# A weight ring of eight halves in the second layer of a hybrid decoder step, and new orders on the engines around it

**Profiler page.** How to read it: one execution, slowest core, us unless ns; L and a number is a source line. 1 busy time by engine, 2 the same in 40 slices (tenths; PEclk the granted TensorE clock), 3 DMA queues, 4 the chain that set the end, 5 groups by cost and what they waited for, 6 DMA issues and landing times.

```text
span 908.0 us, 17998 instructions; the slowest of 8 cores (896.6 to 908.0 us)
## 1 busy us (share of the span) xinstructions
PE 862.8 (95%) x6680; PEld 767.6 (85%) x6680; DVE 498.6 (55%) x882; ACT 385.6 (42%) x738; POOL 52.5 (6%) x94
## 2 busy tenths in 40 slices
PE   8779999998999998898999999999999988999997
PEld 6775885896799675577989999999999768999997
DVE  5799877799521575642576766444493622310005
ACT  3634424434632564556565555333274334110004
POOL 1000101002001403000010000000001010000000
PEclk9989999999999999999999999999999999999999
DMA  8931233204033216908435455555445056888773
GB/s 249 293 117 42 88 127 95 94 1 177 1 106 120 115 53 182 159 16 289 122 135 208 165 187 185 185 170 175 151 164 208 22 198 210 281 284 285 285 281 118
DMA packets 32899, 143.96 MB, mean 159 GB/s; under 512 B 4036, under 2 KB 16716, under 8 KB 18612
## 3 DMA queue, kind: packets, MB, share of 16 engines
q1 hardware_dynamic: 29056, 123.28, 40.5%
q0 software_dynamic: 3472, 19.36, 6.1%
q10 hardware_dynamic: 288, 0.18, 0.1%
HBM read 137.63 MB, written 12.37 MB: 165 GB/s over the span
## 4 chain that ended last, share of the span: by engine, by line
PE 75%; DVE 11%; issue 5%; DMA 5%; ACT 3%; SPq 1%; DVEq 0%; POOL 0%; ACTq 0%; POOLq 0%
PE psum L1361 8%; PE psum L1388 7%; DMA ring<-in_wall 5%; PE psum L803 4%; PE psum L1381 3%; PE psum L1377 3%; PE psum L1376 3%; PE psum L1315 3%; PE psum L1316 3%; PE psum L1318 3%; PE psum L810 3%; PE psum L920 3%; PE psum L913 3%; PE psum L916 3%; PE psum L1030 2%
## 5 line engine op out<-in xcount | busy, mean ns | idle before, releaser
L2192 DVE TENSOR_TENSOR ring_lo<-ring,w_hi_ring 128x2048 fp32r<-128x2048 f32 x38 | 87.0, 2292 | 71.1 <-ACT w_hi_ring L1501 70.6
L1501 ACT ACTIVATE w_hi_ring<-ring 128x2048 fp32r<-128x2048 f32 x38 | 72.5, 1910 | 26.9 <-DMA ring<-in_wall 26.9
L1361 PE MATMUL psum<-region_bm,ring 128*128 128x136 f32 x640 | 76.6, 283 | 3.1 <-ACT region_bm L1771 3.1
L1361 PEld LDWEIGHTS psum<-region_bm,ring 128*128 128x128 f32 x640 | 76.1, 193 | 3.5 <-issue 3.5
L1315 PE MATMUL psum<-x_parts,w_hi_ring 128*128 128x264 f32 x288 | 72.5, 288 | 1.9 <-DVE ring_lo L2192 1.9
L1316 PE MATMUL psum<-x_parts,ring_lo 128*128 128x264 f32 x288 | 71.8, 284 | 0.0
L1376 PE MATMUL psum<-hid_parts,w_hi_ring 128*128 128x264 f32 x256 | 63.0, 285 | 0.0
L1377 PE MATMUL psum<-hid_parts,ring_lo 128*128 128x264 f32 x256 | 63.0, 284 | 0.0
L1388 PE MATMUL psum<-region_h,ring 128*128 128x136 f32 x512 | 59.5, 279 | 0.0
L1388 PEld LDWEIGHTS psum<-region_h,ring 128*128 128x128 f32 x512 | 59.4, 190 | 0.0
L1315 PEld LDWEIGHTS psum<-x_parts,w_hi_ring 128*128 128x128 f32 x288 | 54.2, 188 | 2.6 <-issue 2.5
(11 more groups left out here) (497 smaller groups left out, 1956.5 us busy)
## 6 DMA issues: line engine op xcount, KB each, us to landing
ring<-in_wall SPq DMA_DIRECT2D x107, 1024.0 KB, 6.1
out_kept_a<-in_cache_a POOLq DMA_DIRECT2D x1, 4064.0 KB, 12.5
region_h<-in_xT SPq DMA_DIRECT2D x3, 1024.0 KB, 20.7
s_ca<-region_ca POOLq DMA_DIRECT2D x1, 2304.0 KB, 7.2
region_h<-in_kt_seen POOLq DMA_DIRECT2D x1, 2304.0 KB, 14.1
region_ca<-in_v_seen POOLq DMA_DIRECT2D x1, 2304.0 KB, 12.6
ring<-s_k SPq DMA_DIRECT2D x16, 128.0 KB, 6.4
ring<-s_ca SPq DMA_DIRECT2D x4, 512.0 KB, 9.2
```

The costliest lines, as they stand in the source:

```text
L1361: mm = pe.matmul(outs[m][:, 0:OWN], W[m][:, k, cols_of(m % 2)], X[:, k, 0:OWN], start=k == 0, stop=k == KC - 1)
L1501: act.activation(high_part(h), ring[:, (h % RING) * HALF:(h % RING + 1) * HALF], ACT.Copy).then_inc(w_hi.by(h), 1)
L2192: dve.tensor_tensor(W_LO[:, h % RING], whole, high_part(h).bitcast(F32), ALU.subtract).then_inc(w_lo.by(h), 1)
```

**Timings so far.**

| what | value |
|---|---|
| time, median of 3 runs | 912.9 us (912.06 to 985.75) |
| the profiled execution | 909.57 us |
| its span, slowest core | 908.0 us (cores 896.6 to 908.0) |
| TensorE busy | 862.8 us, 95% of the span, 6,680 matmuls |
| VectorE busy | 498.6 us, 55% |
| ScalarE busy | 385.6 us, 42% |
| GpSimd busy | 52.5 us, 6% |
| the chain that ended last | TensorE 75%, VectorE 11%, issue 5%, DMA 5%, ScalarE 3% |
| DMA moved | 143.96 MB, mean 159 GB/s |

**Reference program.**

```python
for i in range(2):
    h = rmsnorm(x, g_pre_mix[i])
    if i == 0:
        z = h @ w_in_ab                                   # 3 groups of q, k, v, and u
        o, m, l = zip(*[dilated_attn(q[g], k[g], v[g], win, dil) for g, (win, dil) in enumerate(DILATED)])
        w = exp(m - max(m)); out_a = sum(w * o) / sum(w * l)
        y, h_last = s5_scan(u, ...)                       # complex diagonal, 32 groups of 16 channels, 64 states
        zb = gelu(y); out_b = zb * sigmoid(zb @ w_glu + b_glu)
        mix = concat(out_a, out_b) @ w_out_ab
    else:
        q, k, v = split(h @ w_in_c)                       # 16 query heads, 4 key/value heads
        mix = sink_attn(q, k, v, window=128) @ w_out_c
    x = x + rmsnorm(mix, g_post_mix[i])
    x = x + rmsnorm(square(relu(rmsnorm(x, g_pre_ffn[i]) @ w_ff1[i])) @ w_ff2[i], g_post_ffn[i])
    x = x + (p[i] @ w_ple[i]) * sigmoid(rmsnorm(x, g_ple[i]) @ w_ple_gate[i])
```

**Modification.** In the second layer, from the first query weights (`qca`) on, the ring has eight slots: four more lie over regions of the first layer. Their first loads wait until the first layer's `down` units are done. The cached values go to another region, and their load is issued before the last weighing unit instead of behind it. The order of units changes in four places: the mean squares of the chunks among the query units, with the work of ScalarE and VectorE for it ahead of part of the S5 tables; the turns of the first layer's attention, ahead of the scores of their step; the first four output units of the first layer; and the keys, scores and turns of the second layer. The split units of `u` and of the value weights wait for each half of the high part by itself, and ScalarE splits the value weights at another point of its list. The buffer `xu_parts` lies at another offset, and pieces of the S5 tables on VectorE are interleaved differently with the low parts of `u`.

```diff
+DEEP_FROM = HALF_AT["qca"][0]
+
+
+def slot(h):
+
+    if h < DEEP_FROM:
+        return h % RING
+    n = (h - DEEP_FROM) % (2 * RING)
+    return RING + n if n < RING else h % RING
+
+
+def last_in_slot(h):
+
+    n = RING if h < DEEP_FROM else 2 * RING
+    return None if h < RING or DEEP_FROM <= h < DEEP_FROM + RING else h - n
...
-ORDER_C = """qc0 qc1 qc2 qc3 kc0 kc1 sc0 sc1 sc2 sc3 kc2 qc4 qc5 tc0 tc1 sc4 sc5 tc2 tc3 qc6 qc7 sc6 sc7 kc3 scc
-tc4 tc5 vt0 vt1 oc0 oc1 stc tc6 tc7 oc2 soc sotc oc3"""
-TAKEN_C = """ex0 ex1 ex2 ex3 tc0 tc1 tc2 tc3 ex4 ex5 ex6 ex7 tc4 tc5 vt0 vt1 exs oc0 oc1 stc tc6 tc7 oc2 soc oc3"""
-SOFTENED_C = """qc0 qc1 qc2 qc3 kc0 kc1 ms0 ms1 nm0 ms2 nm1 ms3 nm2 kc2 qc4 nm3 qc5 ms4 ms5 nm4 qc6 nm5 qc7 ms6 ms7 nm6 kc3 nm7 mss nms"""
+ORDER_C = """qc0 qc1 qc2 qc3 kc0 sc0 sc1 sc2 sc3 kc1 kc2 tc0 tc1 qc4 qc5 tc2 sc4 sc5 kc3 tc3 qc6 qc7 sc6 sc7
+tc4 tc5 scc vt0 vt1 oc0 oc1 tc6 tc7 stc oc2 soc sotc oc3"""
+TAKEN_C = """ex0 ex1 ex2 ex3 tc0 tc1 tc2 ex4 ex5 tc3 ex6 ex7 tc4 tc5 vt0 vt1 exs oc0 oc1 tc6 tc7 stc oc2 soc oc3"""
+SOFTENED_C = """qc0 qc1 qc2 qc3 kc0 ms0 ms1 nm0 ms2 nm1 ms3 nm2 kc1 nm3 kc2 qc4 qc5 ms4 ms5 nm4 kc3 nm5 qc6 qc7 ms6 ms7 nm6 mss nm7 nms"""
...
     for i in range(PAIRS + LAG + 1):
+        if 0 <= i - LAG < PAIRS:
+            order += [("turn", 2 * (i - LAG) + par) for par in range(2)]
         if i < PAIRS:
             order.append(("scores", i))
-        if 0 <= i - LAG < PAIRS:
-            order += [("turn", 2 * (i - LAG) + par) for par in range(2)]
         if i > LAG:
             order.append(("weigh", i - LAG - 1))
...
+            ring_more = parts.enter_context(nc.sbuf_tensor("ring_more", [P, RING * HALF], F32))
...
-        V_SEEN = tiles(region_ca[:, :], 9)
+        V_SEEN = [tiles(region_ub[:, :], 8)[:, b] for b in range(8)] + [region_k0[:, 0:512]]
...
+        def in_ring(h):
+
+            where = (ring if slot(h) < RING else ring_more), slot(h) % RING * HALF
+            return where[0][:, where[1]:where[1] + HALF]
...
+                if h < DEEP_FROM + RING and h >= DEEP_FROM:
+                    sp.wait_ge(made.sem, made.at(("down", 0, KC - 1)))
+                    return
+                before = user[last_in_slot(h)]
+                if before[:4] == "down" and HALF_AT[before][0] == last_in_slot(h):
                     sp.wait_ge(half_done.sem, half_done.at((int(before[4]), int(before[6]))))
...
-                at, n = (h % RING) * HALF, HALF // 2 if user[h][:3] == "ple" else HALF
-                sp.dma_start(ring[:, at:at + n], a["wall"][h][:, 0:n]).then_inc(w_in[h % RING], 16)
+                n = HALF // 2 if user[h][:3] == "ple" else HALF
+                sp.dma_start(in_ring(h)[:, 0:n], a["wall"][h][:, 0:n]).then_inc(w_in[slot(h)], 16)
...
+            pool.dma_start(region_ub[:, :], a["v_seen"][:, 0:4096]).then_inc(vs_in, 16)
+            pool.dma_start(V_SEEN[8], a["v_seen"][:, 4096:]).then_inc(vs_in, 16)
             pool.wait_ge(made.sem, made.at(("o", 7)))
-            pool.dma_start(region_ca[:, :], a["v_seen"]).then_inc(vs_in, 16)
...
+                    if g == 2 and half == 1:
+                        chunk_ms("c1")
                     for m in range(4):
+                        if g == half == 1 and m == 2:
+                            chunk_ms("c0")
...
-                if g == 1:
-                    chunk_ms("c0")
                 for m in range(4):
                     for k in range(KC):
                         if m == 0:
                             pe.wait_ge(w_lo0.sem, w_lo0.at(HALF_AT[f"q{g}"][k // 4]))
                         mm = pe.matmul(outs[m], WL[k][:, cols_of(m)], XQH[:, k, :], start=False, stop=k == KC - 1)
                     mm.then_inc(made.by(("q", g, m)), 1)
-                chunk_ms(f"c{g}")
-
-
+
+
+            chunk_ms("c2")
...
-            pe.wait_ge(w_hi.sem, w_hi.at(HALF_AT["u"][1]))
...
+                    if k % 4 == 0:
+                        pe.wait_ge(w_hi.sem, w_hi.at(HALF_AT[block][k // 4]))
...
-            first_split_units("out", "mix", False)
+            outs = [begin("out", 0, m)[:, 0:NW] for m in range(4)]
+            for b in range(2):
+                WH, WL = split_weights(f"out0.{b}")
+                for k in range(4):
+                    pe.wait_ge(xh_made.sem, xh_made.at(("mix", k)))
+                    pe.wait_ge(xl_made.sem, xl_made.at(("mix", k)))
+                    for m in (2 * b, 2 * b + 1):
+                        pe.matmul(outs[m], WH[:, k, cols_of(m % 2)], XH[:, k, :], start=k == 0, stop=False)
+                        pe.matmul(outs[m], WL[:, k, cols_of(m % 2)], XH[:, k, :], start=False, stop=False)
+                        pe.matmul(outs[m], WH[:, k, cols_of(m % 2)], XL[:, k, :], start=False, stop=False)
+            W = [split_weights(f"out0.{m // 2}") for m in range(4)]
+            for k in range(4, KC):
+                pe.wait_ge(xh_made.sem, xh_made.at(("mix", k)))
+                for m in range(4):
+                    WH, WL = W[m]
+                    pe.matmul(outs[m], WH[:, k, cols_of(m % 2)], XH[:, k, :], start=False, stop=False)
+                    pe.matmul(outs[m], WL[:, k, cols_of(m % 2)], XH[:, k, :], start=False, stop=False)
+            for k in range(4, KC):
+                pe.wait_ge(xl_made.sem, xl_made.at(("mix", k)))
+                for m in range(4):
+                    mm = pe.matmul(outs[m], W[m][0][:, k, cols_of(m % 2)], XL[:, k, :], start=False, stop=k == KC - 1)
+                    if k == KC - 1:
+                        mm.then_inc(made.by(("out", 0, m)), 1)
...
+            split_early("q2")
+            queries(1)
+            act.wait_ge(q0_taken.sem, q0_taken.all)
+            root_chunk(2, "c1")
+            square_chunk(3, "c2")
...
-            split_early("q2")
-            queries(1)
-            act.wait_ge(q0_taken.sem, q0_taken.all)
-            root_chunk(2, "c1")
-            square_chunk(3, "c2")
             queries(2)
             root_chunk(3, "c2")
...
+            act.wait_ge(scan_done, 1)
+            split_to(HALF_AT["v1"][0])
             act.wait_ge(utw_made, 1)
             v1_high(V1_WHOLE)
-            act.wait_ge(hp_copied, 1)
...
-            split_to(HALF_AT["out0.0"][0])
             out = ready("so")
             act.activation(so, out[:, 0:P], ACT.Copy).then_inc(so_taken, 1)
-            split_to(HALF_AT["out0.1"][0])
+            split_to(HALF_AT["out0.0"][0])
             act.wait_ge(sot_taken, 1)
             mix_hi(range(4))
+            split_to(HALF_AT["out0.1"][0])
...
+            for h in HALF_AT["q2"]:
+                split_lo_early(h)
+            normalise(2, "c1")
+            sum_chunk("c2")
...
+            normalise(3, "c2")
...
-            normalise(2, "c1")
-            sum_chunk("c2")
             dve.tensor_tensor(x1, spread(BB[:, 0], 8), power(PR, 8), ALU.mult)
             tt(x2, spread(BB[:, 1], 8), power(PI_, 8), ALU.mult)
             tt(BT4[:, 0], x1, x2, ALU.subtract)
-            normalise(3, "c2")
-            dve.tensor_tensor(x1, spread(BB[:, 0], 8), power(PI_, 8), ALU.mult)
-            tt(x2, spread(BB[:, 1], 8), power(PR, 8), ALU.mult)
-            dve.tensor_tensor(BT4[:, 1], x1, x2, ALU.add).then_inc(bt_made, 1)
-            dve.wait_ge(bt_made, 1)
...
+            tt(x1, spread(BB[:, 0], 8), power(PI_, 8), ALU.mult)
+            u_low(2)
+            tt(x2, spread(BB[:, 1], 8), power(PR, 8), ALU.mult)
+            u_low(3)
+            dve.tensor_tensor(BT4[:, 1], x1, x2, ALU.add).then_inc(bt_made, 1)
+            dve.wait_ge(bt_made, 1)
...
-                else:
-                    dve.wait_ge(made.sem, made.at(("k", 1, 3, K1_CHUNKS - 1)))
-                    dve.tensor_copy(UTW, UT[:, :, N_BLK - Y_BLKS + 1:UT_COLS]).then_inc(utw_made, 1)
...
+            dve.wait_ge(made.sem, made.at(("k", 1, 3, K1_CHUNKS - 1)))
+            dve.tensor_copy(UTW, UT[:, :, N_BLK - Y_BLKS + 1:UT_COLS]).then_inc(utw_made, 1)
```

More of the change, by code:

```diff
@@ L280, in build @@
         with ExitStack() as parts:
+            parts.enter_context(nc.sbuf_tensor("before_ring_more", [P, starts["q"]], F32))
+            ring_more = parts.enter_context(nc.sbuf_tensor("ring_more", [P, RING * HALF], F32))
+        with ExitStack() as parts:
             pos = 0
@@ L285, in build @@
             w_even = part("w_even", starts["bm"], 2 * HALF)
-            xu_parts = part("xu_parts", starts["bm"] + 2 * HALF, 4 * KC * P)
+            xu_parts = part("xu_parts", starts["bm"] + 4160, 4 * KC * P)
             w_odd = part("w_odd", starts["ub"], 2 * HALF)
@@ L419, in bank @@
             return psum[:, number[unit] % N_BANKS, :]
-        w_in = [sem(f"w_in{r}") for r in range(RING)]
+        w_in = [sem(f"w_in{r}") for r in range(2 * RING)]
         const_in, ident_in, ssm_in, bc_in, h0_in = sem("const_in"), sem("ident_in"), sem("ssm_in"), sem("bc_in"), sem("h0_in")
@@ L547, in loaded @@
         def loaded(h):
-            return w_in[h % RING], 16 * sum(1 for x in range(h % RING, h + 1, RING) if x not in TABLE_HALVES)
```

(35 more changed lines are left out.)

**After the run.** New time over old: 0.9927, so faster.

| what | before | after |
|---|---|---|
| time, median of 12 runs each, compared side by side | 912.38 us | 904.21 us |
| profiled execution; its span on the slowest core | 909.57; 908.0 us | 901.78; 900.2 us |
| spans of the eight cores | 896.6 to 908.0 us | 893.3 to 900.2 us |
| TensorE busy | 862.8 us | 860.3 us |

The ratio is 0.9927 with a 95% interval of 0.9911 to 0.9942 (the two medians alone give 0.9910): 0.7 to 0.9% faster, clear of the noise and within 2%. The time lies in the predicted range of 892 to 911 us. In some runs the cores of one die had a lower granted clock and the time was some per cent longer; the ratios leave them out, and for the first two and the last two experiments, which were compared on one chip where all runs but one of the kernel before (912.28 us) were of that kind, only the other runs are given, without a ratio.

A forecast was written before the change was run, and what follows sets the result against it. TensorE was taken to bound the kernel, busy 862.8 of 908.0 us. Terms of 3.5 + 4 + 1.5 + 1.5 + 0.5 = 11 us off 912.9 us gave 902 us, range 892 to 911 us.

The forecast's parts named there:

- Attention: First layer's attention, 5.9 us idle: turns ahead of the scores and early cached values save 1.5 us.
- Value weights: First split value unit: waiting for one half at a time removes about 1.5 of 2.9 us.
- The start: Start, 13.1 us idle: earlier chunk sums and normalisation, mean-square matmuls spread among the query units, save 4 us.
- the rival that the prediction named for the slower side: VectorE's postponed S5 tables delay kernel matmuls 20 us, giving 922 us; chance 0.03 of slower by over 2%.
- The second layer: Around its attention's end, 7.2 us idle: early ring loads remove a 2.0 us wait, new order hides others; 3.5 us.
- the deeper ring gains nothing in the MLP: Second layer's MLP: TensorE busy 62.76 of 64.00 us, so a deeper ring gains almost nothing.
- The output units: First output units, reordered: they add 0.5 us at most.

The follow-up runs named there:

- the first two: Against the changed kernel: first layer's attention turns back behind the scores, 907.42 us; ScalarE's value-weight split and VectorE's copy put back late, 903.3 to 904.89 us.
- the last two experiments: Against the changed kernel: ring of four with the new second-layer list, 903.87 to 905.0 us; old second-layer list with the ring of eight, 898.9 and 899.9 us.

**Why the prediction was right in its sum and wrong in most of its terms.**

The prediction was 902 us by a sum of 11 us saved; 904.21 us was measured, 8.2 us less than before. In what follows a stretch is the time between two matmuls that both kernels have, and where no core is named its number is the median of the eight cores. The main cause is in the first layer, not in the deeper ring of weight buffers. The turns ahead of the scores shorten the attention by 4.2 us (100.3 to 96.1 us), and an earlier split of the value weights on ScalarE shortens their stretch by 3.9 us (43.0 to 39.1 us). With the turns alone put back behind the scores, the attention takes 100.3 to 101.5 us again on cores 0 to 3 of that kernel. On the slowest core of each profile the two give 3.9 and 2.4 of 7.8 us.

**Attention, predicted 1.5 us, measured 4.2 us.** The prediction gave 1.5 us to the turns ahead of the scores and to an earlier load of the cached values. The place was right; the size was not, since the prediction took a quarter of the 5.9 us idle there without naming the chain. The cached values have no part in it: with them early and the turns put back, the stretch is as long as before. VectorE adds the masks to the scores in four buffers, each of which the transposes (the turns) of two pairs back must have read; the code waits for them. Before, those transposes were queued behind the scores that needed the buffers emptied. VectorE on core 3 before (start, duration, line, and its idle time in brackets):

```profile
346.38 0.59 DVE L2246 TENSOR_SCALAR region_ut<-region_ut,stat 128x704 f32<-128x704 f32 x1
351.96 0.56 DVE L2235 TENSOR_TENSOR region_ut<-psum,region_ca 128x384 f32<-128x384 f32 x1 [5.00 <-PE psum L1079]
...
359.84 0.56 DVE L2235 TENSOR_TENSOR region_ut<-psum,region_ca 128x384 f32<-128x384 f32 x1 [2.54 <-PE psum L1079]
```

It waited for line 1079, the last of the transposes, while TensorE behind it waited for the banks that VectorE had yet to read:

```profile
352.52 0.43 PE L1079 MATMUL psum<-ident,region_ut 128*64 128x128 f32 x2
355.29 1.23 PE L953 MATMUL psum<-region_k,region_ca 64*128 64x384 f32 x4 [2.33 <-DVE region_ut L2235]
...
357.75 1.12 PE L1073 MATMUL psum<-ident,region_ut 128*128 128x128 f32 x4
```

After, on core 5, the same wait of VectorE ends with the scores themselves (line 983), and the scores at 348.16 us come with no wait:

```profile
349.53 0.56 DVE L2286 TENSOR_TENSOR region_ut<-psum,region_ca 128x384 f32<-128x384 f32 x1 [5.03 <-PE psum L983]
```

```profile
346.99 0.66 PE L1102 MATMUL psum<-ident,region_ut 128*128 128x128 f32 x4
...
348.16 0.92 PE L983 MATMUL psum<-region_k,region_ca 64*128 64x384 f32 x4
```

The Trainium skill says on the page "PSUM — Partial Sum Buffer", in "Engine vs sequencer instructions", that matmuls start and complete in program order. By that, the transposes at 357.75 us could not pass the scores that waited 2.33 us. The trace agrees: their input, the buffer normalised at 346.38 us, was ready at 346.97 us (346.38 + 0.59).

**Value weights, predicted 1.5 us, measured 3.9 us, by another step.** The prediction gave the saving to TensorE's wait for one half of the value weights at a time, where before it waited 2.9 us for both. With the early split kept and TensorE waiting for both halves, the stretch still took 39.1 us and the kernel 902.77 us. What counts is that ScalarE no longer waits for the stores of the scan's state before it splits the weights into high and low parts. ScalarE before, on core 3, and after, on core 5:

```profile
216.30 3.71 ACT L1501 ACTIVATE xu_parts<-ring 128x2048 fp32r<-128x2048 f32 x2 [2.85 <-DVE st_o L2186]
```

```profile
211.78 1.91 ACT L1552 ACTIVATE xu_parts<-ring 128x2048 fp32r<-128x2048 f32 x1 [1.94 <-DVE region_bm L2219]
...
215.55 1.90 ACT L1552 ACTIVATE xu_parts<-ring 128x2048 fp32r<-128x2048 f32 x1
```

Both halves were ready 2.6 us earlier (220.01 and 217.45 us), which is when TensorE arrives. With the split late again and the wait by halves the stretch took 40.4 us, so the halves are worth 2.6 us there, but nothing once the split is early. The idle time that they removed, 2.93 - 1.56 = 1.37 us, is close to the 1.5 us predicted. The rest is clock: before, the stretch took 43.1 us on five cores, which ran below full clock behind the wait, and 41.5 us on the three that did not. The Trainium skill says on the page "Perfetto Trace Analysis", in "Optimizing Scalar/DVE Operations", that breaking up instructions may let work complete sooner where ScalarE or VectorE are not saturated but cause bubbles on other engines. The trace agrees only in part: the split had been two instructions already, and what was broken up is TensorE's wait for them; that brought 2.6 us with the late split, and with the early one the number is 39.1 us either way.

**The start, predicted 4 us, measured 3.6 us, of which 2.6 us were lost again.** The term stood for the mean squares of the other chunks, moved among the query units, with VectorE's S5 tables behind them. The first u matmul came at 70.6 instead of 74.2 us. Then the rival that the prediction named for the slower side took place, at a smaller size: VectorE's postponed tables come late, and TensorE waits 2.8 us for them ahead of the first S5 kernel matmul, where before it never waited. The prediction had put 20 us on this delay, a figure that no run shows. The wait costs more than itself on three cores, the slowest among them: the 64 S5 kernel matmuls behind it take 5.38 us on cores 0, 3 and 5 and 3.71 us on the others, as on every core before. So on core 5 nothing is left of the start: the last key matmul of group 1 starts at 207.4 us, as on the slowest core before (207.5 us). The prediction knew that VectorE was busy 83.92 of 100 us there, but counted the two as alternatives and left the rival out of the sum. With the old start put back on all engines the kernel took 903.42 us; the new start is worth nothing that can be measured.

**The second layer, predicted 3.5 us, measured -0.5 us by the median and 1.6 us on the slowest core.** The step that failed adds the gain of the ring of eight halves and that of the new list, the order of keys, scores and turns. They cancel: the ring of eight with the old list took 148.1 us from the first layer's gate to `down`, against 152.1 us in the kernel before, with neither; the new list brought 152.6 us. The ring removes a wait of 2.0 to 3.2 us for weights, which the kernel before has on its four slowest cores. The new list takes 3.83 us of key matmuls from where they stood behind the last scores, and TensorE's wait for ScalarE there grows from 1.06 to 3.91 us. The kernel with the old list and the ring of eight took 898.9 and 899.9 us, faster than the whole change. That the deeper ring gains nothing in the MLP held: 59.2 us for `down` before and after. With the new list the ring is hardly needed, since the keys end earlier and free their slots: with four halves and the new list the kernel took 903.87 to 905.0 us, and no core waited for ring weights in the second layer.

**The output units, predicted 0.5 us at most.** The stretch from there to the gate took 243.1 us before and 243.6 us after: nothing.

So the sum came out near in part by luck: by the medians two terms that were too small, 2.7 us and 2.4 us short, stood against two that were too large, 3 us at the start and 4 us in the second layer. No term counted TensorE's clock, which the waits moved as well: TensorE's busy time fell from 862.8 to 860.3 us with the same number of matmuls. How much of the 3.9 us at the value weights reaches the end was not settled by times alone: the kernel with the late split, 1.3 us longer in its stretch, took 903.3 to 904.89 us, no more than the kernel with the early split and a ring of four, on the same chip.

**What to carry to other kernels.**

When a producer's buffer is freed by a unit that the in-order engine runs later, put that unit first; the wait to look for is the helper engine's, not only the main engine's. Before moving independent work forward, look what it was covering where it stood: 3.8 us of key matmuls hid a softmax. Two parts of a change that remove the same wait do not add, and a gain ahead of a shared table ends where the table is late. Read the slowest cores beside the median: here the median showed 1 us left of the new start, and core 5 nothing.

**What the runs showed of the hardware that was not expected.**

A wait of some 3 us on TensorE could cost more than itself, since on some cores the matmuls behind it ran at a lower clock. Before, eight matmuls of 512 columns behind the 2.93 us wait took 3.31 us on core 0, the same group later 1.99 us:

```profile
219.19 3.31 PE L913 MATMUL psum<-xu_parts,xv_parts 128*128 128x512 f32 x8 [2.93 <-ACT xu_parts L1501]
...
226.40 1.99 PE L913 MATMUL psum<-xu_parts,xv_parts 128*128 128x512 f32 x8
```

From 219 to 225 us the mean granted clock of core 0 was 0.72. On core 3 it was 1.00, and the same wait was followed by a group of 2.06 us, so the cost differs between cores: the stretch took 43.1 us on core 0 and 41.5 us on core 3. In the second layer after, the stretch behind the 3.90 us wait on core 5 shows a mean granted clock of 0.66, a mix of 1.2 and 2.4 GHz (columns: the window and its length; busy us and instructions of TensorE, weight loads, VectorE, ScalarE, GpSimd; granted clock; DMA share, GB/s):

```profile
723.00:728.00 5.00, 1.43 (x24) 0.96 (x22) 4.31 (x12) 3.80 (x13) 0.00 (x0) 1.00 1.01 423
728.00:733.00 5.00, 4.67 (x26) 3.21 (x26) 0.73 (x4) 1.83 (x7) 2.47 (x4) 0.66 0.31 108
```

Mean granted clocks of fixed windows show this for all cores. From 215 to 226 us, at the value weights, it is 0.84 or 0.85 on five of eight cores before and 1.00 on all after; from 346 to 362 us, in the attention, 0.89 to 0.91 on all eight before and 1.00 on five after, cores 0, 3 and 5 staying at 0.89. From 126 to 137 us, around the new wait for the S5 tables, it is 1.00 on all eight before and 0.84 on cores 0, 3 and 5 after. So the two waits that the change removed in the first layer gave back clock as well as idle time, though not on every core, and the two that it added cost both, the one at the S5 tables on three cores and the one in the second layer on all.
